# Decay-weighted chunk scores: whole 128-token blocks instead of two 64-token halves, and one of the two factor products on GpSimd instead of VectorE

## The diff under test

- Score matmuls. Before, levels 0 to 5 were two matmuls for each chunk and head, one for each 64-token half, with 64 weight columns and 32 moved columns, to the two halves of the output partitions; level 6 was one with 64 and 64; the diagonal two with 64 and 64. After, every level is one matmul for each chunk and head with all 128 tokens as weights and 64 moved columns, and the diagonal one with 128 and 128.
- Masked copies. Before, they covered 64 partitions x 512 elements, two to a level, the diagonal four. After, they cover 128 partitions x 512 elements, two to a level, under the mask also in level 6, the diagonal four. Level matmuls now write the same two banks of `aux` in every level, each after the copy of the level before from that bank; before, levels 0 to 5 alternated between two banks.
- The product with k is made on GpSimd, with a semaphore of its own.
- In VectorE's program, the split of the weight strip now stands ahead of the masked copy, and the exponent differences of the next level behind it.

```diff
--- before.py
+++ after.py
@@ -294,8 +294,8 @@
         m_sig, m_f, m_k, m_lf, m_b, m_fresh, m_zero = (
             sem(n) for n in ("m_sig", "m_f", "m_k", "m_lf", "m_b", "m_fresh", "m_zero"))
-        l_diff, l_exp, l_fac, l_mm, l_put = (
-            sem(n) for n in ("l_diff", "l_exp", "l_fac", "l_mm", "l_put"))
+        l_diff, l_exp, l_lowk, l_fac, l_mm, l_put = (
+            sem(n) for n in ("l_diff", "l_exp", "l_lowk", "l_fac", "l_mm", "l_put"))
         i_diff, i_expd, i_expb, i_ke, i_qe, i_tr, i_ket, i_kv, i_state, i_o, i_copy, i_osq, i_ms, i_std, i_on = (
@@ -712,7 +712,6 @@
-        HB = P // 2
         MIX_ORDER = [0, 1, 4, 5, 2, 3, 6, 7]
         def mixed(k):
@@ -733,77 +732,56 @@
         def pe_level(pe, lev):
             if lev < LEVELS:
-                pe.wait_ge(l_fac, 2 * lev + 2)
+                pe.wait_ge(l_fac, lev + 1)
+                pe.wait_ge(l_lowk, lev + 1)
             for cc in range(TB):
                 for hd in range(HH):
-                    at, u = cc * P, HH * cc + hd
-                    if lev < LEVELS - 1:
-                        if u == 0 and lev >= 2:
-                            pe.wait_ge(l_put, 2 * (lev - 1))
-                        for b in range(2):
-                            f = qk[:, lev % 2, hd, at + HB * b:at + HB * (b + 1)]
-                            upper = f.rearrange("p (b two n) -> p b two n", two=2, n=1 << lev)[:, :, 1, :]
-                            mm = nc.tensor.matmul(aux[HB * b:HB * (b + 1), lev % 2, u * HB // 2:(u + 1) * HB // 2], f,
-                                                  upper, start=True, stop=True)
-                            if u == TB * HH - 1:
-                                mm.then_inc(l_mm, 1)
-                    elif lev < LEVELS:
-                        if cc % 2 == 0 and hd == 0:
-                            pe.wait_ge(l_put, 2 * (LEVELS - 2 + cc // 2))
-                        mm = nc.tensor.matmul(aux[0:HB, cc // 2, u % 8 * HB:(u % 8 + 1) * HB],
-                                              qk[:, lev % 2, hd, at:at + HB], qk[:, lev % 2, hd, at + HB:at + P],
-                                              start=True, stop=True)
+                    if lev < LEVELS:
+                        f = qk[:, lev % 2, hd, cc * P:(cc + 1) * P]
+                        upper = f.rearrange("p (b two n) -> p b two n", two=2, n=1 << lev)[:, :, 1, :]
+                        if cc % 2 == 0 and hd == 0 and lev:
+                            pe.wait_ge(l_put, 2 * lev - 1 + cc // 2)
+                        mm = nc.tensor.matmul(aux[:, cc // 2, (cc % 2) * 256 + hd * 64:(cc % 2) * 256 + hd * 64 + 64],
+                                              f, upper, start=True, stop=True)
                         if cc % 2 and hd == HH - 1:
                             mm.then_inc(l_mm, 1)
                     else:
-                        if cc % 2 == 0 and hd == 0:
-                            pe.wait_ge(l_put, 2 * LEVELS - 1 + cc // 2)
-                        for b in range(2):
-                            half = slice(at + HB * b, at + HB * (b + 1))
-                            mm = nc.tensor.matmul(aux[HB * b:HB * (b + 1), cc // 2, u % 8 * HB:(u % 8 + 1) * HB],
-                                                  mk[:, hd, half], mq[:, hd, half], start=True, stop=True)
-                            if cc % 2 and hd == HH - 1:
-                                mm.then_inc(l_mm, 1)
+                        if cc < 2 and hd == 0:
+                            pe.wait_ge(l_put, 2 * LEVELS - 1 + cc)
+                        at = slice(cc * P, (cc + 1) * P)
+                        mm = nc.tensor.matmul(aux[:, cc, hd * P:(hd + 1) * P], mk[:, hd, at], mq[:, hd, at],
+                                              start=True, stop=True)
+                        if hd == HH - 1:
+                            mm.then_inc(l_mm, 1)
         def dve_put(dve, lev):
             if lev == 0:
                 dve.wait_ge(m_zero, 1)
                 dve.wait_ge(in_mask, 16 * 4)
-            if lev < LEVELS - 1:
-                n = 1 << lev
-                dve.wait_ge(l_mm, 2 * lev + 2)
-                ge(dve, l_put, 2 * lev)
-                for b in range(2):
-                    part = slice(HB * b, HB * (b + 1))
-                    dst = score[part, :, :, part].rearrange("p c h (b two n) -> p (c h) b two n", two=2,
-                                                            n=n)[:, :, :, 1, :]
-                    mask = levmask[part, lev, HB // 2 * b:HB // 2 * (b + 1)].rearrange(
-                        "p (b n) -> p b n", n=n).unsqueeze(1).to_broadcast([HB, TB * HH, HB // (2 * n), n])
-                    data = aux[part, lev % 2].rearrange("p (c b n) -> p c b n", b=HB // (2 * n), n=n)
-                    nc.vector.copy_predicated(dst, mask, data).then_inc(l_put, 1)
-            elif lev < LEVELS:
-                dve.wait_ge(l_put, 2 * lev)
+            if lev < LEVELS:
+                nb, n = P >> (lev + 1), 1 << lev
                 for half in range(2):
                     dve.wait_ge(l_mm, 2 * lev + half + 1)
-                    nc.vector.tensor_copy(score[0:HB, 2 * half:2 * half + 2, :, HB:P].rearrange(
-                        "p c h t -> p (c h) t"), aux[0:HB, half].rearrange("p (c t) -> p c t", t=HB)).then_inc(l_put, 1)
+                    dst = score[:, 2 * half:2 * half + 2].rearrange("p c h (b two n) -> p (c h) b two n", two=2,
+                                                                    n=n)[:, :, :, 1, :]
+                    mask = levmask[:, lev].rearrange("p (b n) -> p b n", n=n).unsqueeze(1).to_broadcast(
+                        [P, 2 * HH, nb, n])
+                    data = aux[:, half].rearrange("p (c b n) -> p c b n", b=nb, n=n)
+                    nc.vector.copy_predicated(dst, mask, data).then_inc(l_put, 1)
             else:
-                for half in range(2):
-                    dve.wait_ge(l_mm, 2 * LEVELS + 2 * half + 2)
-                    for b in range(2):
-                        part = slice(HB * b, HB * (b + 1))
-                        nc.vector.copy_predicated(
-                            score[part, 2 * half:2 * half + 2, :, part].rearrange("p c h t -> p (c h) t"),
-                            idmask[part, part].unsqueeze(1).to_broadcast([HB, 2 * HH, HB]),
-                            aux[part, half].rearrange("p (c t) -> p c t", t=HB)).then_inc(l_put, 1)
+                for cc in range(TB):
+                    dve.wait_ge(l_mm, 2 * LEVELS + cc + 1)
+                    nc.vector.copy_predicated(score[:, cc], idmask[:].unsqueeze(1).to_broadcast([P, HH, P]),
+                                              aux[:, cc].rearrange("p (h t) -> p h t", h=HH)).then_inc(l_put, 1)
         def dve_level(dve, lev):
             blo, bup = halves(mb[:], lev)
             dlo, dup = halves(md[:], lev)
             if lev >= 1:
-                dve.wait_ge(l_fac, 2 * lev)
+                dve.wait_ge(l_lowk, lev)
+                dve.wait_ge(l_fac, lev)
             if lev == 0:
                 dve.wait_ge(m_b, HH)
             nc.vector.tensor_tensor(dlo, level_ref(lev), blo, ALU.subtract).then_inc(l_diff, 1)
@@ -811,16 +789,23 @@
         def dve_level_mul(dve, lev):
             dve.wait_ge(l_exp, lev + 1)
-            if lev == 0:
-                dve.wait_ge(m_k, HH)
             if lev >= 2:
                 dve.wait_ge(l_mm, 2 * (lev - 1))
-            dlo, dup = halves(md[:], lev)
-            flo, fup = halves(qk[:, lev % 2], lev)
-            klo, _ = halves(mk[:], lev)
+            _, dup = halves(md[:], lev)
+            _, fup = halves(qk[:, lev % 2], lev)
             _, qup = halves(mq[:], lev)
             nc.vector.tensor_tensor(fup, dup, qup, ALU.mult).then_inc(l_fac, 1)
-            nc.vector.tensor_tensor(flo, dlo, klo, ALU.mult).then_inc(l_fac, 1)
+
+        def pool_level_mul(pool, lev):
+            pool.wait_ge(l_exp, lev + 1)
+            if lev == 0:
+                pool.wait_ge(m_k, HH)
+            if lev >= 2:
+                pool.wait_ge(l_mm, 2 * (lev - 1))
+            dlo, _ = halves(md[:], lev)
+            flo, _ = halves(qk[:, lev % 2], lev)
+            klo, _ = halves(mk[:], lev)
+            nc.gpsimd.tensor_tensor(flo, dlo, klo, ALU.mult).then_inc(l_lowk, 1)
         def act_level(act, lev):
             act.wait_ge(l_diff, 2 * (lev + 1))
@@ -977,10 +962,6 @@
             for i in range(24):
                 st, g = Nth(S_MIX + i), Nth(G_MIX + i)
-                if 6 <= i < 13:
-                    dve_level(dve, i - 6)
-                if 8 <= i <= 14:
-                    dve_put(dve, i - 8)
                 split_lo(dve, st.plus(3))
                 if i < 4:
                     dve.wait_ge(m_sig, i + 1)
@@ -994,13 +975,17 @@
                     for hd in range(HH):
                         nc.vector.tensor_tensor_scan(mb[:, hd], work[:, 0], md[:, hd], 0.0, ALU.mult,
                                                      ALU.add).then_inc(m_b, 1)
```

(9 more changed lines are left out.)

## The computation

```
f      = lower_bound + (1 - lower_bound) * sigmoid(fz)     # forget gate, per token and key channel
b      = cumsum(log f)                                     # within the chunk
score[s, t] = sum_d k[d, s] * q[d, t] * exp(b[d, t] - b[d, s]),   s <= t
o[t]   = sum_s score[s, t] * v[s]  +  (state of earlier chunks) . (q[t] * exp(b[t]))
```

## Where the time went without the edit

| what | value |
|---|---|
| time, median of 3 | 1794.37 us (1792.4 to 1796.74) |
| the profiled execution: time, span | 1792.4 us, 1790.8 us |
| busy share of the span: PE, PEld, DVE, ACT, POOL | 98%, 79%, 54%, 38%, 9% |
| chain that ended last: PE, DVE, ACT | 90%, 6%, 2% |
| 455 to 465 us of the span: PE, DVE, ACT, POOL busy | 10.00, 9.84, 4.38, 0.00 us |
| score matmuls L746, in the stretch 440 to 515 us | x384, 13.7 us busy, 64-column weights, 32 columns moved |
| masked copies L784 | x12 of 64x512, 11.1 us busy |
| products L823 | x7 of 128x1024, 8.5 us busy |
| two projection strips (48 matmuls) in the chain at 548.68 us | 10.93 us |

### Its profile

How to read it: one execution, slowest core, us unless ns; L and a number is a source line. 1 busy time by engine, 2 the same in 40 slices (tenths; PEclk the granted TensorE clock), 3 DMA queues, 4 the chain that set the end, 5 groups by cost and what they waited for, 6 DMA issues and landing times.

```text
span 1790.8 us, 22695 instructions
## 1 busy us (share of the span) xinstructions
PE 1750.8 (98%) x8408; PEld 1407.9 (79%) x8408; DVE 968.1 (54%) x1244; ACT 677.5 (38%) x945; POOL 165.0 (9%) x163
## 2 busy tenths in 40 slices
PE   8999999999999999999999999998999999999999
PEld 6888888877887787876888888875777777788887
DVE  4333358866974654556333333335968769744442
ACT  4322322135445355535322232225454554733221
POOL 0000000112004502012000000003010120000000
PEclk9999999989999999999999999999999999999999
DMA  5223346623221334222322333321222222143331
GB/s 206 94 94 95 102 151 204 202 68 112 70 85 48 130 118 153 71 71 71 117 94 94 96 103 98 103 94 53 83 92 92 87 86 82 59 130 106 106 103 63
DMA packets 50317, 182.71 MB, mean 102 GB/s; under 512 B 5648, under 2 KB 5904, under 8 KB 50000
## 3 DMA queue, kind: packets, MB, share of 16 engines
q1 hardware_dynamic: 44352, 161.50, 27.7%
q10 hardware_dynamic: 4896, 14.96, 2.5%
q0 software_dynamic: 1008, 5.41, 1.0%
HBM read 179.75 MB, written 2.10 MB: 102 GB/s over the span
## 4 chain that ended last, share of the span: by engine, by line
PE 90%; DVE 6%; ACT 2%; issue 1%; DMA 0%; DVEq 0%; ACTq 0%
PE proj L364 80%; PE aux L467 2%; DVE w_lo L356 1%; DVE y L1507 1%; PE aux L1353 1%; PE aux L1340 1%; ACT w_hi L349 1%; PE aux L1145 1%; PE aux L690 1%; PE proj L1166 1%; DVE h L502 1%; DVE a_lo L506 0%; PE aux L1330 0%; DVE score L784 0%; PE aux L1333 0%
## 5 line engine op out<-in xcount | busy, mean ns | idle before, releaser
L356 DVE TENSOR_TENSOR w_lo<-raw,w_hi 128x1024 fp32r<-128x1024 f32 x304 | 393.0, 1294 | 449.5 <-ACT w_hi L349 442.3
L364 PE MATMUL proj<-a_hi,w_hi 128*128 128x512 f32 x1504 | 596.8, 397 | 16.6 <-DVE a_lo L1856 8.5
L364 PE MATMUL proj<-a_lo,w_hi 128*128 128x512 f32 x1504 | 587.9, 391 | 0.0
L364 PE MATMUL proj<-a_hi,w_lo 128*128 128x512 f32 x1504 | 587.9, 391 | 0.0
L349 ACT ACTIVATE w_hi<-raw 128x1024 fp32r<-128x1024 f32 x304 | 320.0, 1054 | 281.1 <-PE proj L364 243.5
L364 PEld LDWEIGHTS proj<-a_hi,w_hi 128*128 128x128 f32 x1504 | 283.8, 189 | 83.4 <-issue 21.6
L364 PEld LDWEIGHTS proj<-a_lo,w_hi 128*128 128x128 f32 x1504 | 284.0, 189 | 60.3 <-issue 2.6
L364 PEld LDWEIGHTS proj<-a_hi,w_lo 128*128 128x128 f32 x1504 | 283.8, 189 | 59.9
L364 PE MATMUL proj<-hid_hi,w_lo 128*128 128x512 f32 x352 | 139.0, 395 | 0.0
L364 PE MATMUL proj<-hid_hi,w_hi 128*128 128x512 f32 x352 | 139.0, 395 | 0.0
L364 PE MATMUL proj<-hid_lo,w_hi 128*128 128x512 f32 x352 | 139.0, 395 | 0.0
(11 more groups left out here) (298 smaller groups left out, 1966.1 us busy)
## 6 DMA issues: line engine op xcount, KB each, us to landing
raw<-stream SPq DMA_DIRECT2D x304, 512.0 KB, 3.5
ctxk<-ada_in ACTq DMA_DIRECT2D x12, 512.0 KB, 3.6
ctxv<-ada_in ACTq DMA_DIRECT2D x12, 512.0 KB, 3.3
h<-x_in SPq DMA_DIRECT2D x4, 512.0 KB, 6.7
out<-h ACTq DMA_DIRECT2D x8, 256.0 KB, 2.0
btab<-rpb_in POOLq DMA_DIRECT2D x4, 384.0 KB, 3.5
side<-mem_in POOLq DMA_DIRECT2D x1, 1024.0 KB, 5.1
side<-ctx_in POOLq DMA_DIRECT2D x1, 1024.0 KB, 5.7
```

The costliest lines, as they stand in the source:

```text
L356: nc.vector.tensor_tensor(w_lo[:, st.slot], raw[:, st.slot], w_hi[:, st.slot].bitcast(F32), ALU.subtract).then_inc(lo_ready, 1)
L364: mm = nc.tensor.matmul(dst, a, b, start=start and n == 0, stop=stop and n == 2)
```

## Measured

New time over old: 1.0093, so slower.

The changed kernel took 1810.51 us (median; 1809.25 to 1811.55) beside 1793.38 us for the kernel before on the same chip: ratio 1.0093, 95% interval 1.0075 to 1.011, so 13 to 20 us slower. The forecast was 1802.5 us, range 1796 to 1808.

What follows compares the result with a forecast made beforehand. TensorE was taken to bound the kernel where the change acts, so longer score blocks add to the end: 11 (blocks) - 1.15 (gap) - 1.7 (clock), about +8 us, giving 1802.5 us, range 1796 to 1808 us.

Steps and rivals of the forecast that it cites:

- the price of the blocks: TensorE's score blocks: 3.57 us each, a level and its strip from 7.65 to about 9.03 us, 11 us added in all.
- off the path: VectorE loses 8 us of products, copies unchanged; GpSimd's product takes 2.3 to 3.1 us; nothing added to the time.
- a round of at most 9.4 us: Differences 2.4, Exp 1.9, then the longer of GpSimd's product and VectorE's work, up to 5.1; beside 9.0 us on TensorE.
- a whole strip of 5.5 us: Shared banks of aux: the masked copy must finish within a strip, 5.5 us, of which it takes 1.5 to 2.7.
- The gap ahead of the first score block: TensorE's 3.08 us gap: the first level no longer waits behind L823, 1.15 us less.
- even odds: Granted clock at the first level: a gap of about 2 us may save 3.4 us; half counted, 1.7 us.
- strongest way to a faster kernel: Score blocks: 64 moved columns set the pace, block stays 2.0 us, gap and clock bring 4.5 us, 1790 us; faster 0.07.

## Looking back

### Why the prediction was wrong

The direction, slower, was right, and so was the price of the blocks; the range missed by 2.5 us, on what was said of VectorE and GpSimd. The medians differ by 17.1 us, the profiled executions by 19.3: 3.0 of them lie ahead of any changed instruction, where the granted clock was lower (0.69 against 0.77 from 388 to 410 us), and 16.3 between the last copy of q and the transposes, the stretch with the changed levels.

**Main cause: the score blocks, 11.0 of the 16.3 us that the changed stretch lost.** The prediction priced 128 weight columns and not the columns moved, 9.03 us for a level and its strip, and 11 us in all. With the score blocks changed alone, levels start 9.07 us apart where they had started 7.66 apart. The span from the first score block to the transposes grew by 12.6 us, from 64.8 to 77.4, and the kernel took 1804.5 against 1795.4 us (ratio 1.0056). Before, level 5 was 64 instructions in pairs to the two halves of the array, with 64 weight columns and 32 moved, and took 1.99 us. The chain of the kernel before at level 6 and at the diagonal:

```profile
495.47 2.01 PE aux L753 x32
...
503.14 2.02 PE aux L763 x64
```

Level 6 is 32 instructions of the same 64 weight columns without a partner, the diagonal 64 of them in pairs, both with 64 columns moved. So the partner cost nothing, and neither did the 32 more columns moved. The whole-block matmul takes 0.110 us per instruction (3.52 over 32) with 64 columns moved and 0.112 with 128 (3.57 over 32). The pairing was given up, and the saved instruction count bought nothing. The Trainium skill, "TensorE: Matmul & The Clock Gate", section "LDWEIGHTS (loading the stationary operand)", says that a load's time goes by its columns; by its formula 128 columns are estimated at 107 ns, and the trace agrees with 110. The Trainium skill, "TensorEngine Tiling (Array Packing)", "Key Properties", says that different tiles can load weights and multiply in parallel: by the 2.02 us with a partner and the 2.01 without, the trace agrees.

The 12.6 us of that run hold 1.6 us that are the clock's: its granted clock stood at 0.50 for about 10.2 us around the first level, and the first level's period was 13.99 us. In the changed kernel, with the same blocks, it was about 6.8 us, as in the kernel before, and the period 12.39 (10.80 before). So in the changed kernel the blocks cost 1.6 us in the first period and 9.4 in the seven behind it, 11.0 us, the price forecast. (The forecast put a block at 3.57 us and a strip beside it at 5.46; they took 3.52 and 5.54.) What sets the length of the stretch at 0.50 is open.

**The step that failed: "off the path" for VectorE and GpSimd, priced at nothing, cost 5.9 us.** The prediction took the two engines as independent, gave GpSimd's product 2.3 to 3.1 us and let VectorE's product, split and copies run beside it, in a round of at most 9.4 us. In the changed kernel the product took 3.40 us, and VectorE's split, whose two operands are in SBUF, stood still until it ended, to judge by the times of the two: 3.38 us for 1.22. The round became 1.23 (product with q) + 3.38 (split) + 1.28 (copies) + 2.3 (differences) + 1.9 (Exp), 10.0 us with the overlaps, where TensorE needs 9.07. The prediction had also given the masked copies a whole strip of 5.5 us in which to clear the shared banks; they came behind the held split, and TensorE waited 1.12, 1.18 and 0.71 us for them, and 1.53 us for ScalarE's copy of v, which the late round had pushed back. With these waits the seven periods behind the first level took 69.3 us, against 63.4 with the blocks alone: 5.9 us. With the product with k back on VectorE, the split took 1.22 us, the waits were gone and the span from the first score block to the transposes was 77.4 in place of 81.7 us. That is 4.3 us and not 5.9, as this run too had the longer stretch at 0.50 and lost 1.6 us by it in the first level. With GpSimd writing nearly as long (3.01 us) but reading nothing, the split took 1.22 us and the waits were gone as well, so it is GpSimd's reading and not its being busy.

The Trainium skill, "SBUF — State Buffer", section "Who interferes with whom", states that a VectorE instruction with two inputs in SBUF contends with a GpSimd instruction that reads SBUF, and not with one that only writes. The traces agree: 3.38 us beside the product, 1.22 beside the writes.

It needed the new order as well. With the old order the collision stayed (the product with q took 3.42 us), but the split and the copies ran beside the Exp, the round was 8.1 us, and the span from the first score block to the transposes was 77.4 us. Either half undone removes every wait behind the first block. By time, the changed kernel in the old order took 1805.1 us, 5.4 less than the changed kernel's median; with the product with k back on VectorE it took 1808.7 us, which the time does not separate from the changed kernel. With shorter blocks the old order does not prevent the waits: with only GpSimd's product moved, a level needs 7.65 us on TensorE and VectorE's round was 8.5 us, and the span from the first score block to the transposes grew from 64.8 to 70.5 us, the time from 1795.4 to 1798.9 us. The banks were not shared there, so the waits do not need them. Whether the shared banks add to the changed kernel's waits while the split is held, no run shows.

The trace of the kernel before had shown the effect. In its timeline, the same instruction on VectorE with GpSimd beside it and with GpSimd not yet running:

```profile
397.42 0.75 DVE L506 SCALAR_TENSOR_TENSOR a_lo<-h,cols,a_hi 128x512 fp32r<-128x512 f32 x1
...
401.70 1.13 POOL L522 TENSOR_SCALAR h<-h,cols 128x512 f32<-128x512 f32 x1 [0.63 <-DVE a_lo L506]
402.19 1.18 DVE L506 SCALAR_TENSOR_TENSOR a_lo<-h,cols,a_hi 128x512 fp32r<-128x512 f32 x1
```

**The gap ahead of the first score block: 1.15 us less was foreseen, 0.6 came.** TensorE waits there for VectorE's first product with q. The same collision lengthened it to 1.77 us: it began at 446.40 us, and GpSimd's product ran until 447.08 us (timeline of the changed kernel):

```profile
444.24 2.84 POOL L808 TENSOR_TENSOR qk<-md,mk 128x1024 f32<-128x1024 f32 x1 [19.55 <-ACT md L812]
```

**The clock: the prediction gave even odds that the shorter gap would keep TensorE at full clock, and counted half of 3.4 us; nothing came.** In the changed kernel the granted clock was 0.50 from 451 to 457 us after a gap of 2.49 us, and its first level took 3.3 us longer than a level at full clock (12.39 for 9.07), as before (10.80 for 7.65). With GpSimd's writes in place of its product, a gap of 1.95 us left the clock full, and the first period was 9.15 us: 3.2 us less than in the changed kernel. The four executions of that kernel lie at 1802.0 and 1808.1 us, which suggests that the same kernel keeps or loses the clock from one execution to the next; only one of them has a trace, so that is not shown. With only GpSimd's product moved, the clock fell after a wait of 1.34 us (to 0.58 on average from 474 to 478 us) and stayed full after one of 2.27 us (1.00 from 485 to 489 us). The length of one gap does not settle it, and even odds were fair; the range should have been wider for it.

The sum by the traces: 11.0 for the blocks + 5.9 for collision and order - 0.6 for the gap, and nothing for the clock, = 16.3 us, foreseen as 11 - 1.15 - 1.7 = 8. So the miss of about 8 us is 5.9 for the collision, 1.7 for the clock and 0.5 for the gap.

The prediction's strongest way to a faster kernel, a block that stays at 2.0 us, did not come: it took 3.52.

### What to carry to other kernels

When small matmuls stand in pairs on the two halves of the array, count weight columns per pass before merging them: halving the instructions here cost 1.5 us a block. Work moved to GpSimd is not off VectorE: see which VectorE instructions with two SBUF operands will run while it reads, and add to VectorE's round about what GpSimd's work takes alone (here 2.2 us were added to the split, and the product took 2.35 at its shortest). And when a round on one engine is near the bound, as here 9.8 of 10 us, its order decides: keep work that needs nothing, such as the split and the copies, beside the other engine's Exp.

### What the runs showed of the hardware that was not expected

GpSimd is slowed too when VectorE was there first. The product of the same level, the fourth, took 2.35 us with VectorE's old order, where VectorE was at its masked copies when it began, and 3.40 us in the changed kernel, where VectorE's product with q (1.23 us) had begun 0.05 us ahead of it; that is near 2.35 + 1.2, one after the other. How much of the 3.40 us is waiting was not measured apart.
